# A hybrid decoder layer on one core: softmax of the sample attention cut in smaller pieces, its weighted sum signalled by halves, its key loads moved between queues, and the recurrence's loop written out

## The diff under test

In the sample attention:

- ScalarE takes the root after group 0 instead of 1, and the two exponentials after groups 5 and 6, one each, instead of both after group 5.
- VectorE's `soft` is split in `soft_ahead`, called before the sums of a group, and `soft_behind`, called after them. Reciprocal and the scaling of half 0 stand before the sums of group 1, the scaling of half 1 and the mask after them, the maximum after the sums of group 2 instead of 1. The others keep their place between the sums (after group `g` has become before group `g+1`), but for the rope part, which comes before the sums of group 0.
- TensorE signals `pv_done` after each half of PV; SyncE waits for half 0 before `ck` pages 0 to 15, and for half 1 before the rest. Places that needed the whole of PV wait for twice the count.
- From sample 2 on, ScalarE's 8 key loads a sample are GpSimd's, which then has 17 instead of 9.

In the recurrence, the loop over steps 2 to 13 is written out on all engines.

```diff
-        act_keys = lambda b: ACT_KEYS.get(b, [13, 14, 15, 28, 29, 30, 31, NPG])
-        pool_keys = lambda b: POOL_KEYS.get(b, [*range(8, 13), *range(24, 28)])
+        act_keys = lambda b: ACT_KEYS.get(b, [])
+        pool_keys = lambda b: POOL_KEYS.get(b, [*range(8, 16), *range(24, NK)])
...
-                    if b >= 2:
-                        sp.wait_ge(pv_done, b - 1)
                     for g in range(NK):
+                        if b >= 2 and g in (HALVES[0][0], HALVES[1][0]):
+                            sp.wait_ge(pv_done, 2 * (b - 2) + half_of(g) + 1)
...
-                        last.then_inc(pv_done, 1)
+                            last.then_inc(pv_done, 1)
...
-                    if g == 1:
+                    if g == 0:
                         act.wait_ge(ss_total, b + 1)
                         nc.scalar.activation(rk[:], ssk[:, u], ACT.Sqrt, bias=eps[:], scale=1.0 / QK).then_inc(rt_ready, 1)
-                    if g == 5:
-                        for h, (lo, hi) in enumerate(HALVES):
-                            act.wait_ge(sub_ready, 2 * b + h + 1)
-                            nc.scalar.activation(sc[:, u, lo:hi], sc[:, u, lo:hi], ACT.Exp).then_inc(exp_ready, 1)
+                    if g in (5, 6):
+                        h = g - 5
+                        lo, hi = HALVES[h]
+                        act.wait_ge(sub_ready, 2 * b + h + 1)
+                        nc.scalar.activation(sc[:, u, lo:hi], sc[:, u, lo:hi], ACT.Exp).then_inc(exp_ready, 1)
...
+                def scale(b, h):
+                    u, (lo, hi) = b % 2, HALVES[h]
+                    s4 = sc[:, u, lo:hi].rearrange("p n (h t) -> p n h t", h=H)
+                    chain(tt(s4, s4, rk[:, lo:hi].unsqueeze(3).broadcast_to([P, hi - lo, H, TS]), ALU.mult))
...
-                        chain(tt(s4, s4, rk[:].unsqueeze(3).broadcast_to([P, NK, H, TS]), ALU.mult))
-                        chain(tt(sc[:, u, NPG], sc[:, u, NPG], new_mask[:].rearrange("p h t -> p (h t)"), ALU.add))
-                        nc.vector.tensor_reduce(mx[:], sc[:, u].rearrange("p n q -> p q n"), AX.X, ALU.max).then_inc(mx_ready, 1)
+                        scale(b, 0)
...
+                def soft_behind(b, g):
+                    if g == 1:
+                        scale(b, 1)
+                        chain(tt(sc[:, u, NPG], sc[:, u, NPG], new_mask[:].rearrange("p h t -> p (h t)"), ALU.add))
+                    if g == 2:
+                        nc.vector.tensor_reduce(mx[:], sc[:, u].rearrange("p n q -> p q n"), AX.X, ALU.max).then_inc(mx_ready, 1)
...
                     for g in range(NG):
+                        if b:
+                            soft_ahead(b - 1, g)
                         if b < DB:
...
                             sums(b * NG + g)
                         if b:
-                            soft(b - 1, g)
+                            soft_behind(b - 1, g)
...
-            for n in range(-1, 2):
-                run(n)
-            with eng.Fori(0, 3) as q:
-                p = [(q * 4 + k, q + k // 4, k % 2, q * 2 + k // 2, k % 4) for k in range(7)]
-                for k in range(2, 6):
-                    step(p[k - 2], p[k - 1], p[k], p[k + 1])
-            for n in range(14, 22):
+            for n in range(-1, 22):
                 run(n)
```

More of the change, by code:

```diff
@@ L1394, in soft @@
                     u = b % 2
-                    if g == 1:
+                    if g == 0:
                         act.wait_ge(ss_total, b + 1)
                         nc.scalar.activation(rk[:], ssk[:, u], ACT.Sqrt, bias=eps[:], scale=1.0 / QK).then_inc(rt_ready, 1)
-                    if g == 5:
-                        for h, (lo, hi) in enumerate(HALVES):
-                            act.wait_ge(sub_ready, 2 * b + h + 1)
-                            nc.scalar.activation(sc[:, u, lo:hi], sc[:, u, lo:hi], ACT.Exp).then_inc(exp_ready, 1)
-                        if b == 0:
+                    if g in (5, 6):
[3 more added lines that the diff above has]
+                        nc.scalar.activation(sc[:, u, lo:hi], sc[:, u, lo:hi], ACT.Exp).then_inc(exp_ready, 1)
+                        if b == 0 and h == 1:
                             act.wait_ge(o_in, 32)
@@ L1406, in _ @@
                 for b in range(DB + 1):
-                    keys = act_keys(b + 1)
+                    keys = act_keys(b + 1) if b + 1 < DB else []
                     each = -(-len(keys) // (NG - 1))
@@ L1416, in _ @@
                             soft(b - 1, g)
-                        if b + 1 < DB:
-                            if g == 0:
-                                keys_free(act, b + 1)
+                        if keys:
                             load_keys(act, b + 1, keys[each * g:each * g + each], kp_in)
@@ L1452, in _, with soft_ahead @@
                 chain = Chain(v, soft_chain)
-                def soft(b, g):
+                def scale(b, h):
+                    u, (lo, hi) = b % 2, HALVES[h]
+                    s4 = sc[:, u, lo:hi].rearrange("p n (h t) -> p n h t", h=H)
+                    chain(tt(s4, s4, rk[:, lo:hi].unsqueeze(3).broadcast_to([P, hi - lo, H, TS]), ALU.mult))
+                def soft_ahead(b, g):
                     u = b % 2
-                    s4 = sc[:, u].rearrange("p n (h t) -> p n h t", h=H)
                     if g == 0:
@@ L1464, in soft @@
                         v.wait_ge(sc_out, (b + 1) * NG)
-                        chain(tt(s4, s4, rk[:].unsqueeze(3).broadcast_to([P, NK, H, TS]), ALU.mult))
-                        chain(tt(sc[:, u, NPG], sc[:, u, NPG], new_mask[:].rearrange("p h t -> p (h t)"), ALU.add))
-                        nc.vector.tensor_reduce(mx[:], sc[:, u].rearrange("p n q -> p q n"), AX.X, ALU.max).then_inc(mx_ready, 1)
-                    if g == 3:
+                        scale(b, 0)
+                    if g == 4:
                         v.wait_ge(mxT_done, b + 1)
@@ L1472, in soft @@
                         nc.vector.tensor_scalar(diag[:], ident[0:HQ, 0:HQ], m64[:], None, ALU.mult).then_inc(diag_ready, 1)
+                    if g == 7:
+                        v.wait_ge(pv_done, 2 * b + 2)
+                        nc.vector.reciprocal(rl[:], mi[0:HQ, KVR:KVR + 1]).then_inc(rl_ready, 1)
+                        v.wait_ge(rl_ready, b + 1)
+                        nc.vector.tensor_scalar(an[:], mi[0:HQ, 0:KVR], rl[:], None, ALU.mult).then_inc(an_ready, 1)
+                    if g == 8:
+                        v.wait_ge(anT_done, b + 1)
+                        nc.vector.tensor_copy(anT[:], mi[:, 0:HQ]).then_inc(anT_copied, 1)
+                def soft_behind(b, g):
+                    u = b % 2
+                    if g == 1:
[3 more added lines that the diff above has]
+                        nc.vector.tensor_reduce(mx[:], sc[:, u].rearrange("p n q -> p q n"), AX.X, ALU.max).then_inc(mx_ready, 1)
                     if g == 4:
@@ L1477, in soft @@
                                ALU.subtract).then_inc(sub_ready, 1)
-                    if g == 5 and b == 0:
+                    if g == 7 and b == 0:
                         v.wait_ge(th_ready, 1)
@@ L1482, in soft @@
                         nc.vector.tensor_scalar(cg[:], cg[:], 0.5, None, ALU.mult).then_inc(gate_ready, 1)
[L1483 to L1490, removed]
                 def outputs(b):
@@ L1500, in _ @@
                     for g in range(NG):
+                        if b:
+                            soft_ahead(b - 1, g)
                         if b < DB:
                             if g == 0 and b >= 2:
-                                v.wait_ge(pv_done, b - 1)
+                                v.wait_ge(pv_done, 2 * (b - 1))
                             sums(b * NG + g)
                         if b:
-                            soft(b - 1, g)
+                            soft_behind(b - 1, g)
                         if b >= 2 and g == 0:
```

## The computation

```python
def page_step(carry, pg):                 # one page = 128 cached tokens, 32 pages a sample
    phys = page_table[:, pg]
    k, v = mla_keys(pool_ckv[layer, phys], pool_kpe[layer, phys], cos, sin, w_ukv, g_kn)
    s = einsum('bqhd,bkhd->bhqk', q, k) * SCALE
    return update(carry, s, v), None      # running softmax; then one step for the 8 new tokens

def step(S, inp):                         # RWKV-7, 8 heads of 64, 2048 prompt tokens + samples
    r_t, w_t, k_t, v_t, kk_t, b_t = inp
    sa = einsum('bhij,bhj->bhi', S, kk_t)
    S = S * w_t - sa[..., None] * b_t + v_t[..., None] * k_t
    return S, einsum('bhij,bhj->bhi', S, r_t)
```

## Where the time went without the edit

| | us |
|---|---|
| median of 3 runs | 4356.91 |
| the three runs | 4357.87, 4344.06, 4356.91 |
| the profiled execution | 4343.86 |
| its span | 4342.3 |
| PE busy | 4017.6 (93%) |
| DVE busy | 1687.1 (39%) |
| ACT busy | 1207.9 (28%) |
| POOL busy | 338.0 (8%) |
| first key product of the sample attention (L1322) | 1718.3 |
| last instruction of the sample attention on DVE (L1498) | 2226.95 |
| first L2310 of the recurrence | 2240.71 |
| first product of the merge (L2534) | 3074.75 |

### Profiler output for the unedited kernel

The page is one execution under the profiler, slowest core; times in us unless marked ns, Lnnn a source line. Parts: engine busy times, 40 slices in busy tenths (PEclk is TensorE's granted clock), DMA queues, the critical chain, the costliest instruction groups (busy, mean ns, idle before and its releaser), DMA issues. The chain is left out here.

```text
span 4342.3 us, 79496 instructions
## 1 busy us (share of the span) xinstructions
PE 4017.6 (93%) x31933; PEld 2615.6 (60%) x31933; DVE 1687.1 (39%) x3111; ACT 1207.9 (28%) x2601; POOL 338.0 (8%) x507
## 2 busy tenths in 40 slices
PE   8999999999799997989869888887799999999999
PEld 4555555556466665656558777776455555555774
DVE  4541000036566664555557777775111111110111
ACT  4330000025455553545434344444100000000000
POOL 1000000000000002433201111111000000000000
PEclk9999999999899998999979999998899999999999
DMA  3102211123412102111111111111321321122220
GB/s 108 35 25 70 95 60 52 53 69 107 121 30 56 34 26 56 48 48 43 45 39 34 35 36 42 34 27 20 108 90 51 97 70 51 51 78 79 66 73 34
DMA packets 335104, 249.07 MB, mean 57 GB/s; under 512 B 100402, under 2 KB 305864, under 8 KB 328598
## 3 DMA queue, kind: packets, MB, share of 16 engines
q1 hardware_dynamic: 309878, 198.60, 16.3%
q0 software_dynamic: 13968, 43.10, 2.9%
q10 hardware_dynamic: 10896, 2.27, 0.3%
HBM read 178.40 MB, written 65.49 MB: 56 GB/s over the span
## 5 line engine op out<-in xcount | busy, mean ns | idle before, releaser
L242 PE MATMUL z_acc<-hT,z_wt 128*128 128x424 f32 (+1 forms) x2320 | 827.0, 519 | 0.0
L2534 PE MATMUL m_gp<-hT,m_wg 128*128 128x384 f32 (+1 forms) x2304 | 707.6, 461 | 15.7 <-DMA m_wg<-in_w_oa 15.7
L242 PEld LDWEIGHTS z_acc<-hT,z_wt 128*128 128x128 f32 x2320 | 440.9, 190 | 378.9 <-issue 378.9
L2534 PEld LDWEIGHTS m_gp<-hT,m_wg 128*128 128x128 f32 x2304 | 429.0, 191 | 271.9 <-DMA m_wg<-in_w_oa 15.9
L2576 ACT ACTIVATE m_sg<-m_gp 128x384 f32<-128x384 f32 (+1 forms) x144 | 66.9, 464 | 1126.4 <-PE m_gp L2534 1126.4
L2541 PE MATMUL m_op<-m_o,m_wg 128*128 128x384 f32 (+1 forms) x1152 | 364.3, 459 | 0.0
L921 PE MATMUL a_S<-a_kh,a_qh 96*128 96x512 f32 (+3 forms) x640 | 292.6, 541 | 13.8 <-DMA a_kh<-kT 13.8
L1322 PE MATMUL s_kn<-s_wuk,s_ckT 128*128 128x512 f32 x528 | 293.2, 638 | 6.3 <-ACT s_sq L1391 6.3
L2541 PEld LDWEIGHTS m_op<-m_o,m_wg 128*128 128x128 f32 x1152 | 214.3, 190 | 127.2
L2589 DVE SCALAR_TENSOR_TENSOR m_sg<-m_sg,m_op 128x384 f32<-128x384 f32 x96 | 50.0, 521 | 590.6 <-PE m_op L2541 590.6
L1036 DVE TENSOR_REDUCE a_mx<-a_S 128x1 f32<-128x512 f32 (+3 forms) x320 | 192.5, 608 | 122.9 <-PE a_S L921 76.6
(11 more groups left out here) (420 smaller groups left out, 5601.9 us busy)
## 6 DMA issues: line engine op xcount, KB each, us to landing
m_wg<-in_w_in SPq DMA_DIRECT2D x72, 512.0 KB, 3.9
zT<-z_st SPq DMA_DIRECT2D x21, 1056.5 KB, 5.9
s_ck<-in_cache_ckv SPq DMA_DIRECT2D x256, 64.0 KB, 1.7
z_wt<-in_w_in SPq DMA_DIRECT2D x29, 512.0 KB, 4.1
r_raw<-zT SPq DMA_DIRECT2D x48, 256.5 KB, 3.0
m_xb<-in_x_prompt POOLq DMA_DIRECT2D x16, 512.0 KB, 4.5
out_y_p<-m_yb POOLq DMA_DIRECT2D x16, 512.0 KB, 3.0
qT<-p_qkT SPq DMA_DIRECT2D x16, 384.0 KB, 3.3
```

The source lines that it names most:

```text
L242: last = nc.tensor.matmul(acc[c][:, 0:tn], wt[:, u, k], hT[:, k, t0:t0 + tn], start=(k == 0), stop=(k == KD - 1))
L2534: last = mm(gp[i % 2][:, 0:tn], wg[:, w % NWT, q], hT[:, q, t0:t0 + tn], start=(q == 0), stop=(q == KD - 1))
```

## Expected

TensorE, busy 93% of the span, was taken as the bound. Gains 6.7 + 6.3 + 19.2 + 11 + 12.4 = 55.6 us off 4343.86 give 4288.3; half of 13 added makes 4295 us, range 4262 to 4320.

## On the chip

Change in run time: -1.6%.

| | before | changed |
|---|---|---|
| median (runs) | 4355.16 (4) | 4281.62 (4) |
| lowest to highest | 4344.06 to 4357.87 | 4276.37 to 4285.32 |
| profiled execution | 4343.86 | 4283.10 |
| ratio | | 0.9837, 95% interval 0.9825 to 0.9849 |

What follows compares the result with a forecast made beforehand.

Steps and rivals of the forecast that it cites:

- The maximum: Sample attention: TensorE's wait for the maximum grows from 1.03 to 1.69 us, group 2's copy wait goes; net gain 6.7 us.
- The squares: Sample attention: TensorE's wait for ScalarE's squares before PV goes, the second half exponential hidden behind PV; gain 6.3 us.
- The pages: Sample attention: both `ck` page waits per iteration go, SyncE keeping 2.1 us spare; gain 19.2 us, 13.2 if pages are late.
- no wait at L1317 would be left: Sign in the sample attention: TensorE's 1.63 us wait for VectorE's copy of scores disappears, with none at L1317.
- The clock: Sample attention: of 15.2 us lost to TensorE's lower clock, 11 come back, between 6.3 and 15.2; 1.27 per pair of waits.
- The key loads: Sample attention: moving eight key loads a sample from ScalarE to GpSimd costs and gains nothing.
- The loop: Recurrence: writing out the loop gains 12.4 us, 10.4 from two back edges and 2.0 from the steps after; bounds 8.3 to 38.
- The level: Whole kernel: two of three runs lay 13 us above the profiled execution, so half of that was added to 4288.3.
- SyncE as the bound: Rival, sample attention: SyncE's page issues become the bound, 20 us worse, 4315 us; chance 0.13.
- The single wait for the maximum: Rival, sample attention: the 1.69 us wait keeps dropping the clock, 4.7 us worse, 4300 us; chance 0.13.
- Code loading in straight code: Rival, recurrence: twelve written-out steps each stand 6.03 us for code, 72.4 us lost, 4367 us; chance 0.04.
- Code that is quicker everywhere: Rival, recurrence: written-out steps all run quicker, loop gain 24 instead of 12.4, clock back in full, 4279 us; chance 0.18.

Runs made afterwards that it cites:

- the version in which TensorE never waits: Changed kernel with scores copied before squares are summed, maximum before group 2's copy and sum, four SyncE key loads on GpSimd: 4268.4 us; again 4266.6 us, 0.9805 of before.
- the kernel with one edge: Kernel before with two turns of the recurrence's loop instead of three and steps 10 to 13 written out: 4334.4 us in one execution.
- three loops that never jump back: Kernel before with the loop of three turns replaced by three loops of one turn each: 4337.6 us in one execution.
- the kernel in which only the page waits were gone: Kernel before with PV signalled by halves and nothing else changed: 4318.8 us in one execution.

## Looking back

### Why the prediction was right, and where its sizes were off

**The result** lies in the range, 13 us below the value, and the way was right. 55.6 us were forecast against the profiled execution, 60.8 came. The waits were right but for one that was missed; that the sum came so near is in part luck, as the parts on the clock and the loop show.

**The maximum**: a wait of 1.69 us was worked out from VectorE's order, 1.70 to 1.74 was measured in each of seven iterations. 18.5 became 12.0. Right.

**The squares**: 6.3 became nothing. Right, and the wait did not come back at group 6 for the half exponential there.

**The pages**: 19.2 became nothing. Right; signalling halves did it alone. SyncE's spare time was put at 2.1 us an iteration and is about 1.3, since an iteration is 55.8 and not 56.2 and its issues take a little longer. The 54.5 us of TensorE work behind the 56.2 were too many. All 12 page waits lie in the six iterations, so the 19.2 us were not to be cut by 6/7, and the window began 1.4 us before PV, not within 1. Between the two starts of PV the waits sum to 40.3 us, so it is (378.84 - 40.3 - 15.2) / 6 = 53.9; the version in which TensorE never waits shows 53.0.

**The wait that was missed**: that TensorE would wait for the scores' copy at group 0, 3.2 us in all. The step said that no wait at L1317 would be left. I had followed the copy only at group 4, where it was on view, and not asked what else the page waits covered.

**The clock**: mis-sized. 11 us were taken as the gain, between 6.3 and 15.2, the middle taken because a single wait of 1.7 lies in length between the longest single one shown and a pair. No such wait dropped the clock: 1.00 in every iteration. So the term is its upper bound, 15.2; the 2 us more by which busy time fell stood in no term. The price of 1.27 a pair was an average and no price of a pair by itself. In the kernel before, the clock fell behind the maximum and copy in four of six iterations and behind the pages in five. With PV by halves only, the maximum and copy stand alone (1.03 and 1.63) and the clock is 1.00 in all six. With PV signalled once, pairs of page waits about as long as before (0.8 to 1.2, then 2.0 to 3.9) stand beside the single 1.70, and it is 1.00 in four of six and 0.97 in two. So neither pair alone explains what both together cost, and what decides it stays open. Terms of the attention as measured: 6.5 - 3.2 + 6.3 + 19.2 + 15.2 = 44.0 of 46.7; the 2 us of busy time and 0.6 are not assigned.

**The key loads**: nothing, as forecast.

**The loop**: 12.4 forecast, 11.7 between the two profiles, but this agreement is luck. The twelve steps themselves fell by 21.2 (490.45 to 469.22, fourth to sixteenth mark), and the straight steps behind them, which nobody changed, grew by 9.4. Over all traces: the three kernels that keep the loop's three turns (834.0, 837.7, 841.0) have a mean of 837.6, and the nine with the twelve steps written out lie between 813.9 and 823.6 with a mean of 819.8: 17.8 us, in the twelve steps 24.9, with 6.6 given back behind them. So 12.4 is about 5 too small for the stage and half of what the steps gained. The bare edges are 10 of it (42.95 against 37.95 in the kernel with one edge, twice). Another 7.2 to 9.4 is TensorE's wait for `r_Xt`, one a looped step. The prediction held the step at 2777.52 to be "without an odd wait" and so put the looped steps' own cost at nothing; it has this wait as well, 0.7 us of it. What else the steps gained, and why the stage behind them grew, is open; the place of the code is possible, for both.

The rule of the Trainium skill (Runtime: NRT & Kernel Launch, Instruction fetch mechanics) that a taken branch to code outside the fetched pages stalls until that page is loaded agrees with the 4.09 us at the one edge left. That crossing into the next block of straight code is mostly hidden agrees less, with 52.5 us of idle time for issue in the changed recurrence whose steps moved with the code.

**The level**: half of 13 us was added for the runs that lay above the profiled one. In four runs before's median is 11.3 above its profiled execution, and the changed kernel's is 1.5 below. That makes 12.8 of the 73.5 us, and the quick recurrence of the profiled execution (834.0 against the mean of 837.6) is part of it.

**The rivals**: SyncE as the bound did not happen in the changed kernel, but it did as soon as 2.2 us more were taken from TensorE's waits. The single wait for the maximum did not drop the clock. Code loading in straight code cost nothing net. Code that is quicker everywhere was true of the twelve steps: 24.9 us in the mean, where this rival had 24; the stage kept 17.8 of them.

### What to carry to other kernels

A wait that is removed uncovers the next one behind it: before an edit is costed, go through each resource that the engine passes at that point, not only through those that show a wait. Edits that remove different waits can share one gain, here the clock, and then do not add up: 30.8 and 26.1 us alone, 46.7 together. Softmax work that runs on another engine is best placed by when its result is wanted, and copies that free a bank for TensorE go before sums whose result is wanted later. Where an engine only issues DMAs, count them times the interval against the iteration; it was the next bound here, within 1.3 us of 56. A loop with its number in a register costs more than its jumps: look for a wait that comes once in each looped step and in no straight one.

### What was not expected of the hardware

In straight code TensorE stood idle for issue in pieces of up to 1.9 us, 48 to 57 us in all over the recurrence in nine traces, and at which steps it did so changed when 128 small instructions were put ahead. With those 128 increments put in, the stage that ends behind them grew by 10.8 us. A jump back cost 4.0 to 4.4 us on TensorE and 3.2 to 4.3 on VectorE, in the seven edges of four traces; three loops that never jump back cost no gap over 2.5 us. Looped steps with their number in registers had one wait of TensorE for VectorE each, 7.2 to 9.4 us in twelve, that no other kernel had. And two waits of 1.0 and 1.6 us close together went with the lower clock in four of six iterations of the kernel before, and in none of the kernel in which only the page waits were gone.
